# Norms of four main row tiles moved from the prefix stage into the conv groups, with loads let go at other steps

**Profile.** The page is one execution under the profiler, slowest core; times in us unless marked ns, Lnnn a source line. Parts: engine busy times, 40 slices in busy tenths (PEclk is TensorE's granted clock), DMA queues, the critical chain, the costliest instruction groups (busy, mean ns, idle before and its releaser), DMA issues.

```text
span 1308.1 us, 19081 instructions; the slowest of 8 cores (1297.1 to 1308.1 us)
## 1 busy us (share of the span) xinstructions
PE 1222.8 (93%) x6320; PEld 580.6 (44%) x6320; DVE 513.1 (39%) x951; ACT 437.1 (33%) x738; POOL 485.8 (37%) x501
## 2 busy tenths in 40 slices
PE   2578899999999999999899999999999999999997
PEld 0243344444444455555444444454444444444443
DVE  5455455677422157777308333420000450000145
ACT  2354444222211137777532222343320113331011
POOL 1267100000000058888564222256640136663012
PEclk9789899999999999999999999999999999999999
DMA  9968900385664040000574222994545549846233
GB/s 168 189 181 180 159 7 1 46 127 87 98 96 65 8 74 2 1 2 1 88 125 111 97 97 81 172 207 74 89 73 76 119 138 184 129 65 93 45 90 128
DMA packets 86016, 123.30 MB, mean 94 GB/s; under 512 B 4640, under 2 KB 69152, under 8 KB 85920
## 3 DMA queue, kind: packets, MB, share of 16 engines
q0 software_dynamic: 67632, 70.26, 37.8%
q1 hardware_dynamic: 15984, 43.43, 10.4%
q10 hardware_dynamic: 2304, 8.39, 1.6%
HBM read 175.54 MB, written 16.78 MB: 147 GB/s over the span
## 4 chain that ended last, share of the span: by engine, by line
PE 86%; DMA 5%; DVE 2%; ACT 2%; issue 2%; POOL 1%; SPq 1%; DVEq 0%; POOLq 0%; ACTq 0%
PE PS L306 84%; DMA ring<-w_in 4%; PE PS L477 1%; DMA scr<-x_main 1%; SPq L238 1%; ACT X L485 1%; PE PS L1018 0%; DVE AR L980 0%; ACT Z L485 0%; DVE scr L437 0%; POOL Z L1118 0%; ACT scr L1004 0%; PE PS L945 0%; PE PS L942 0%; POOL ring L238 0%
## 5 line engine op out<-in xcount | busy, mean ns | idle before, releaser
L306 PE MATMUL PS<-X,ring 128*128 128x512 bf16 x2560 | 570.7, 380 | 10.8 <-ACT scr L1042 6.5
L306 PEld LDWEIGHTS PS<-X,ring 128*128 128x128 bf16 x2560 | 249.7, 98 | 310.8 <-issue 17.7
L306 PE MATMUL PS<-ring,Z 128*128 128x512 bf16 x896 | 207.5, 386 | 11.2 <-DMA ring<-w_in 7.1
L306 PEld LDWEIGHTS PS<-ring,Z 128*128 128x128 bf16 x896 | 88.2, 99 | 119.3 <-issue 21.4
L1281 DVE TENSOR_TENSOR AR<-PS,G_t 128x512 f32<-128x512 f32 x16 | 11.1, 692 | 294.5 <-PE PS L306 294.5
L1262 ACT ACTIVATE scr<-PS 128x512 f32<-128x512 f32 x128 | 76.3, 597 | 140.4 <-PE PS L306 89.1
L306 PE MATMUL PS<-Y,ring 128*128 128x512 bf16 x512 | 120.0, 379 | 0.0
L306 PE MATMUL PS<-ring,X 128*128 128x512 bf16 x512 | 117.8, 379 | 1.8 <-DVE AR L980 1.8
L306 PE MATMUL PS<-ring,Y 128*128 128x512 bf16 x512 | 113.4, 379 | 0.0
L1265 POOL TENSOR_TENSOR Z<-scr 128x512 bf16<-128x512 f32 x64 | 67.1, 1053 | 37.8 <-ACT scr L1262 33.2
L1265 POOL TENSOR_TENSOR Y<-scr 128x512 bf16<-128x512 f32 x64 | 66.6, 1041 | 36.8 <-ACT scr L1262 30.9
(11 more groups left out here) (167 smaller groups left out, 1342.5 us busy)
## 6 DMA issues: line engine op xcount, KB each, us to landing
ring<-w_ff POOLq DMA_DIRECT2D x32, 1024.0 KB, 8.9
ring<-w_in POOLq DMA_DIRECT2D x17, 1024.0 KB, 16.3
scr<-x_main SPq DMA_DIRECT2D x25, 512.0 KB, 6.5
ring<-w_ada POOLq DMA_DIRECT2D x12, 1024.0 KB, 12.4
scr<-h1s SPq DMA_DIRECT2D x32, 256.0 KB, 5.3
y<-scr ACTq DMA_DIRECT2D x16, 512.0 KB, 4.6
h1s<-scr SPq DMA_DIRECT2D x12, 512.0 KB, 5.3
scr<-x_pre SPq DMA_DIRECT2D x8, 512.0 KB, 16.3
```

The lines of the kernel that those rows point to most:

```text
L306: S.op("pe", lambda e: e.matmul(out, lhsT, rhs, start=start, stop=stop), reads=list(lkeys) + list(rkeys), writes=[okey])
```

**Starting point.**

| | before |
|---|---|
| median of three runs | 1316.8 us |
| profiled execution | 1309.52 us |
| span of its slowest core (core 7) | 1308.1 us |
| spans of the eight cores | 1297.1 to 1308.1 us |
| TensorE matmul busy | 1222.8 us (93%) |
| VectorE / ScalarE / GpSimd busy | 513.1 / 437.1 / 485.8 us |
| chain that ended last | TensorE 86%, DMA 5%, VectorE 2%, ScalarE 2% |
| TensorE idle before L306 matmuls on ring and Z | 11.2 us, most of it for the load of w_in |

**Computes.**

```python
u = rmsnorm(h, norm1_w) * (1 + sc1) + sh1               # sc1, sh1 ... from silu(c) @ w_ada + b_ada
q, k, v, og, cb, cc, cx, ga, gb = split(u @ w_in)
ret = head_groupnorm(retention(rot(q), rot(k) * 128 ** -0.5, v))   # recurrent state over 64-row chunks
y_ret = (silu(og) * ret) @ w_ret_out
y_conv = (cb * causal_conv3(cc * cx)) @ w_conv_out
h = h + g1 * ((sigmoid(ga) * y_ret + sigmoid(gb) * y_conv) @ w_o)
u2 = rmsnorm(h, norm2_w) * (1 + sc2) + sh2
h = h + g2 * (relu(u2 @ w_ff1) ** 2 @ w_ff2)
out = rmsnorm(h, final_norm_w)
```

**Modification.** Pair 2 is loaded with the other prefix pairs, behind the landing of the key weights (before: behind an earlier weight chunk). Main pairs 8 and 9 are loaded when pair 2 is scaled (before: when pairs 5 and 6 are). The folds follow the keys by three steps and no longer four; the transposes of prefix tiles 4 to 7 all stand in step 3. The first two conv weight chunks are let go at steps 6 and 8 (before: 4 and 7). The norms of pairs 12 and 13 (main rows 8 to 11, counted in tiles) leave the folds behind the loop for conv groups 0 and 1, those of pairs 14 and 15 go from groups 4 and 6 to 6 and 7; some of their rows lie in other scratch tiles, and pairs 13 to 15 are loaded at other places. In every four conv groups the transposes lie two, one, one in the second to fourth group (before: one, one, two), and one of the four is evicted by VectorE.

```diff
--- before.py
+++ after.py
@@ -311,7 +311,7 @@
 
         xbuf = {"n": 0}
 
-        x_extra = {24: "G", 25: 5, 26: 4, 27: 6, 28: "G", 29: 5, 30: "state", 31: 6}
+        x_extra = {24: "G", 25: 5, 26: "state", 27: "cos", 28: "G", 29: 5, 30: "sin", 31: 6}
 
         def x_stage(i):
             if 6 <= i < 14:
@@ -322,6 +322,10 @@
                 return G_t[:, :], ["G", ("G", 1)]
             if j == "state":
                 return state, ST4
+            if j == "cos":
+                return AR[:, 0:1024], [("AR", 0)]
+            if j == "sin":
+                return AR[:, 1024:2048], [("AR", 1)]
             return scr[j][:, :], SK(j)
 
         def load_x(src, t, gate=()):
@@ -606,7 +610,10 @@
             kind, t = pairs[n_next[stage]]
             n_next[stage] += 1
             (x_sq, x_rs, x_sc)[stage](kind, t)
-            if stage == 2 and 6 <= n_next[2] < 10:
+            if stage == 2 and n_next[2] == 3:
+                pair_load()
+                pair_load()
+            if stage == 2 and 8 <= n_next[2] < 10:
                 pair_load()
 
         pair_load()
@@ -617,7 +624,6 @@
         pair_do(1)
         for op_ in p_tab[10:18]:
             op_()
-        pair_load([("ring", 3)])
         cload(predec[:, :], predec_d, "predec")
         tmp_m = [rA[1], rB[1]]
         tmp_mk = [rAk[1], rBk[1]]
@@ -629,7 +635,7 @@
         pair_do(2)
         mod_Tk(0, 8, [2, 3], tmp_m, tmp_mk)
         s_wk, k_wk = ring_use()
-        for n in range(5):
+        for n in range(6):
             pair_load([k_wk])
         for kp in range(4):
             p_tpart(0, kp, 4 + kp, "act" if kp % 2 == 0 else "dve")
@@ -646,21 +652,21 @@
                 pair_do(2)
             if n_next[1] < n_next[0]:
                 pair_do(1)
-            if t >= 4:
-                p_m(t - 4, range(4), MA)
-            for kp in {2: (0, 1), 3: (2, 3), 5: (0,), 6: (1,), 7: (2, 3)}.get(t, ()):
+            if t >= 3:
+                p_m(t - 3, range(4), MA)
+            for kp in {3: (0, 1, 2, 3), 5: (0,), 6: (1,), 7: (2, 3)}.get(t, ()):
                 p_tpart(1 if t < 4 else 2, kp, 2 + kp % 2, "act")
             if g == 2:
                 p_tpart(3, i, 2, "act")
             if t in sq_at:
                 pair_do(0)
-            if t in (13, 14):
+            if t == 13:
                 pair_load()
             if t == 11:
                 S.op("dve", lambda e: e.tensor_copy(out=uTh[:, :, :].rearrange("p (a b) m -> p a b m", a=2),
                                                     in_=Z[:, 6:8, :].rearrange("p a (b m) -> p a b m", b=4)[:, :, :, 510:512]),
                      reads=[uT_key(3, k) for k in R8], writes=["uTh"])
-            if t in (4, 7, 10):
+            if t in (6, 8, 10):
                 ring_open(rstate["limit"] + 1)
             if t == 10:
                 cload(kdec[:, :], kdec_d, "kdec")
@@ -686,14 +692,12 @@
             if n_next[2] < n_next[1]:
                 pair_do(2)
 
+        pair_load()
         for t in range(12):
             p_m(t, [4], [2])
-        norm_tail()
-        p_m(12, range(4), MA)
         m_tpart(0, 0, 1, "dve")
         for t in range(12):
             p_m(t, [5], [3])
-        norm_tail()
         m_tpart(0, 1, 0, "act")
         p_m(13, range(4), MA)
         m_tpart(0, 2, 1, "dve")
@@ -712,8 +716,6 @@
             for t in range(16):
                 p_m(t, [k], [b])
             m_evict(k, b)
-        pair_load()
-        pair_load()
         ring_open(len(chunks))
         cload(posi[:, :], posm_d, "posi")
         m_tab = table_ops(scr[5][:, :], SK(5), scr[6][:, :], SK(6), [state, state], [ST4, ST4])
@@ -788,13 +790,16 @@
                     n = c_groups[0]
                     c_groups[0] += 1
                     if n < 12:
-                        if n % 4 == 3:
-                            m_tpart(1 + n // 4, 2, nbank(), "act")
-                            m_tpart(1 + n // 4, 3, nbank(), "act")
-                        elif n % 4 > 0:
-                            m_tpart(1 + n // 4, n % 4 - 1, nbank(), "act")
-                        if n in (4, 6):
+                        if n % 4 == 1:
+                            m_tpart(1 + n // 4, 0, nbank(), "act")
+                            m_tpart(1 + n // 4, 1, nbank(), "dve")
+                        elif n % 4 > 1:
+                            m_tpart(1 + n // 4, n % 4, nbank(), "act")
+                        if n in (0, 1, 6, 7):
                             norm_tail()
+                        if n == 2:
+                            pair_load()
+                            pair_load()
                     elif n >= 17 and n % 2 == 1 and mod_list:
                         mod_list.pop(0)[1]()
                     else:
```

**Effect.** Faster: a run takes 1.0% less time than it did.

The changed kernel took 1302.9 us (median of four runs, 1301.6 to 1304.8), against 1314.1 to 1318.7 us of the kernel before: a ratio of 0.9896, 95% interval 0.9869 to 0.9923. Held later against another set of runs of the kernel before, on one chip with them, the same changed kernel gave 0.9951 (0.9937 to 0.9964); there it took 1304.5 and the kernel before 1311.0 us. Runs in which the cores of one die had a lower granted clock are left out of all ratios and medians. The ratios are those on record; they are not the quotients of the two medians, and differ from them by up to 0.0008 here.

A forecast was written before the change was run, and what follows sets the result against it. TensorE was taken to bound the kernel nearly everywhere, with its idle time before 235 us to be won. The terms 6.8 + 2 + 2 - 2 gave about 9 us less: 1308 us, 8 in 10 between 1299 and 1317.

The forecast's parts named there:

- The wait in the fold stage: Where prefix keys are folded: TensorE waits 6.76 us behind norms of main rows 8 to 11; moving them saves 6.8 us.
- the clock behind it: Fold stage, after that wait: clock drops to 0.83, 16 matmuls take 5.41 us, not 3.62; about 2 us saved.
- The conv: Conv groups at finished row blocks: spreading ScalarE's four evictions, whose worst case held TensorE 1.95 us, gives back about 2 us.
- the worst wait: Conv, where a row block is finished: ScalarE's evictions held TensorE 1.95 us, then a few tenths more per matmul.
- the third row block: Conv: the wait there may stay in part, since two norms still stand just ahead, in neighbouring groups; no size given.
- The prefix start: Start of the prefix: weights land earlier, but first rotary products wait for pair 2; a loss of 2 us, softened by earlier folds.
- The wait of 5.63 us at the next transposes: Prefix start, TensorE's transposes: this wait was expected to stay or grow a little, within the 2 us loss.
- The sum: Whole kernel: 6.8 + 2 + 2 - 2, about 9 us less, kept to the end as TensorE hardly waits for 240 us.

**Why the prediction was right in its direction and uneven in its terms.**

The time was forecast as 1308 us, 9 us below 1316.8, and 1302.9 was measured; in later runs beside the kernel before it was 1304.5 against 1311.0 us. The main cause is what was named: in the kernel before, VectorE and ScalarE come to the norms of main rows 8 to 11 in the midst of the prefix folds, wait there for the load of these rows, and hold back the evictions that TensorE needs, which cost TensorE 6.76 us on the slowest core. With these norms alone put back into their old place, all else of the change kept, the kernel took 1307.9 us where the kernel before took 1309.3, a ratio of 0.9994 (0.9984 to 1.0005), against 0.9951 (0.9937 to 0.9964) for the whole change beside runs of the kernel before on another chip. With the norms alone moved the ratio was 0.9976 (1305.4 us), with the order of the conv transposes alone changed (the spread) 0.9985 (1306.2 us), and with both, but the loads, the lag of the folds and the weight chunks of the prefix as before (without the prefix part), 0.9958. So the moved norms are the largest part, 0.24% by themselves and 0.43% when they are taken out. The spread is a second one, 0.15% by itself; the 0.18% that it adds to the moved norms lie inside the intervals.

That nothing was gained without the moved norms does not mean that nothing else gains: there the first conv half (16 groups) was 3.1 us shorter than in the kernel before, and the stretch from the first transposes among the last folds to the conv 2.7 us longer, in the mean of the cores of one trace.

- **The wait in the fold stage (6.8 us) and the clock behind it (2 us).** Right in kind, too large in size. Four groups of transposes of main rows stand between the last prefix folds, and the third of them waited for the evictions. With the norms in place but fed with rows that had landed, that wait fell from as much as 6.76 us to 2.1 us or less, and the kernel took 1304.6 us against 1309.3. So most of the long waits is the landing of the load and 2.1 us is the work of the norms themselves. The size was read from one core: core 7, the slowest, waited 6.76 us, but the eight cores waited 2.1 to 6.8 us, 3.9 us in the mean. From the first transposes of the stage to the conv the change saved 6.2 us on core 7 (30.9 to 24.7 us) and 3.0 us in the mean (27.7 to 24.7), where 8.8 us were forecast. For the time of the slowest core the larger number counts, as long as no other core takes its place; in the profile after, core 0 did.
- **What the forecast left out.** It took the wait away and put nothing in its place. But the list of VectorE also holds statistics of main rows 6 and 7 (pair 11), which wait for a load, ahead of the last rotary product, and the first transposes of the stage come behind that. Their wait rose from 2.1 to 4.5 us in the mean, and behind it 12 folds took 3.7 to 5.1 us on seven cores, and 2.75 us on one, as in the kernel before. The moved norms alone, with the prefix as before, had a wait of 2.2 us and got the stretch behind it down to 22.1 us. With the prefix part but the norms in their old place the wait was 4.6 us. With the moved norms and the spread, without the prefix part, it was 2.9 us. So most of it goes with the prefix part and not with the moved norms; which of that part's steps does it was not tried.
- **The conv (2 us less).** 1.4 us in the mean (96.4 to 95.0) in one trace of the change and 0.5 us in a second (95.9): less than forecast, and the difference of two larger terms that the forecast did not price. The spread alone saved 3.2 us (96.4 to 93.2), and the moved norms alone cost 4.4 us (to 100.9), by waits for ScalarE's evictions and the lower clock behind them. The forecast read the spread's gain off the worst wait, which the spread hardly touched: 1.95 us became 1.85. What went were short waits: on core 7 ten waits of 4.3 us in all became four of 2.5 us, and the clock held behind them. What was said of the third row block (the second that the conv groups transpose), that a wait may stay since two norms stand ahead of it, came true with 1.83 us; and the norms that were moved ahead of another row block gave that one a wait of 1.9 to 2.1 us where 0.17 had been.
- **The prefix start (2 us lost).** The key weights landed earlier, the products began at 46 to 49 us and not at 51 to 53, and the first rotary products then waited for the rows of pair 2, 3.75 us on core 7, as forecast. The wait of 5.63 us at the next transposes, which was to stay or grow, fell to 2.41. On core 7 the first transposes of the fold stage came 2.5 us later (125.8 and 123.3 us), near the forecast loss, but in another place: TensorE was done ahead of them at 120.5 and 120.8 us, and the loss is the longer wait for pair 11. In the mean there was no loss (122.6 and 122.7 us). The times of the whole change and of the change without this part, 0.9951 and 0.9958, lie within each other's intervals.
- **The sum.** On core 7 the trace has 6.2 us won in the fold stage, 1.7 us in the conv and 2.5 us lost ahead of them, 5.3 us in all where 9 were forecast; in the mean of the cores 4.4 us. The forecast's 9 us (0.7%) lies between the two measured ratios, 1.0% and 0.5%. That is in part luck, since its largest term was too large and the 14 us of the first comparison stand in no trace. The traces bear out the smaller one: the slowest profiled core gained 5 us (1308.1 to 1303.2), and beside runs on the same chip the slowest core gained 6 us. The larger ratio has three runs of the kernel before at 1314 to 1319 us in it, where those of the later comparisons gave 1306.8 to 1312.3 us, and 1309.5 us the execution that was profiled. Why those three were longer was not found; no trace of them exists.

Two pages of the Trainium skill bear on this. "PSUM — Partial Sum Buffer", in its section on engine and sequencer instructions, says that the queues of ScalarE, VectorE and GpSimd are strictly first in, first out; the trace agrees, since in the kernel before two evictions (0.99 us) stood behind a statistics step for which VectorE was idle for 6.03 us. "TensorE: Matmul & The Clock Gate", in its section on what is actually happening, says that the clock has two levels, 1.2 and 2.4 GHz, and goes by how busy TensorE has been; this case agrees in part: in the changed kernel the granted clock was 0.50 on core 0 during the folds behind a wait of 4.66 us, and 0.72, between the two levels, on core 7 behind 5.34 us, but it stayed at 1.00 on core 1 behind 3.63 us.

**What to carry to other kernels.**

Look in the lists of the evicting engines for instructions that wait for a load, and put them where the load has surely landed and where those engines have time; then price the place they go to as carefully as the place they leave, for here the conv got 4.4 us longer until the evictions there were spread. Read a wait on all cores before it goes into a sum: 6.76 us on the slowest core were 3.9 us in the mean. And try the parts of a change one by one: the part that let loads go at other steps went with a longer wait, 4.5 us in place of 2.1, and with no gain that could be measured.

**What the runs showed of the hardware that had not been expected.**

One and the same load wait differs widely between cores that run the same program: 2.1 to 6.8 us in the kernel before, and in that execution the four odd cores had 2.91, 5.42, 5.78 and 6.76 us, three of the even ones 2.1 to 2.4. Which cores wait long is not fixed: with the norms alone put back, core 0 waited 7.73 us and core 3 2.17.

A wait can also cost more than its length, and not on every core. At the end of the second row block that the conv groups transpose, all eight cores of the changed kernel waited 1.83 or 1.84 us. On four of them the 41 matmuls behind it then took 10.70 us, core 7 among them, and on the other four 9.01, so that 1.7 us came on top or did not. Here is core 1, where the clock held (start us, us, instructions, [idle before, releaser]):

```profile
195.54 0.38 PE L306 MATMUL PS<-X,ring 128*128 128x512 bf16 x1 [1.83 <-ACT X L489]
196.21 9.01 PE L306 MATMUL PS<-X,ring 128*128 128x512 bf16 x41 [0.29 <-ACT X L489]
```

What sets these cores apart was not found.
